# FFN gate product by seven quarter products instead of eight, with the weight sums formed and split on VectorE

**Profiler page.** How to read it: one execution, slowest core, us unless ns; L and a number is a source line. 1 busy time by engine, 2 the same in 40 slices (tenths; PEclk the granted TensorE clock), 3 DMA queues, 4 the chain that set the end, 5 groups by cost and what they waited for, 6 DMA issues and landing times.

```text
span 2617.1 us, 31979 instructions
## 1 busy us (share of the span) xinstructions
PE 2602.7 (99%) x11804; PEld 2118.9 (81%) x11804; DVE 893.4 (34%) x1585; ACT 1117.8 (43%) x1635; POOL 1131.0 (43%) x478
## 2 busy tenths in 40 slices
PE   9999999999999999999999999999999999999999
PEld 7888887878877788888888888878888778888887
DVE  4223136751345332221132231458423453322210
ACT  5333235843546443332243332467445464433321
POOL 5444444455432344444444444444544324444443
PEclk9999999999999999999999999999999999999999
DMA  5333624423323223332333322243233222333322
GB/s 163 96 96 98 221 88 120 108 89 105 108 64 99 86 91 98 96 98 96 97 103 96 96 93 97 88 127 102 85 109 100 71 91 89 98 96 97 99 89 77
DMA packets 258614, 263.01 MB, mean 100 GB/s; under 512 B 9574, under 2 KB 243174, under 8 KB 258518
## 3 DMA queue, kind: packets, MB, share of 16 engines
q1 hardware_dynamic: 253178, 251.65, 31.2%
q10 hardware_dynamic: 5340, 10.02, 1.2%
HBM read 252.25 MB, written 10.57 MB: 100 GB/s over the span
## 4 chain that ended last, share of the span: by engine, by line
PE 95%; DVE 3%; ACT 1%; DMA 1%; issue 0%; SPq 0%; ACTq 0%; POOL 0%; DVEq 0%; POOLq 0%
PE ps L1382 29%; PE ps L1386 29%; PE ps L1387 29%; PE ps L1622 1%; PE ps L1680 1%; PE ps L1695 1%; PE ps L1640 1%; PE ps L1644 1%; PE ps L1645 1%; DVE scan L1195 1%; DVE scan L1187 1%; DVE u_parts L1160 0%; DVE scan L1192 0%; PE ps L1565 0%; PE ps L1569 0%; PE ps L1570 0%
## 5 line engine op out<-in xcount | busy, mean ns | idle before, releaser
L547 POOL TENSOR_TENSOR wlo<-raw,whi 128x1024 fp32r<-128x1024 f32 x466 | 1129.6, 2428 | 1464.7 <-ACT whi L571 1464.5
L1382 PE MATMUL ps<-h_lo,whi 128*128 128x512 f32 x2272 | 887.5, 391 | 4.8 <-DVE y L1127 4.6
L1387 PE MATMUL ps<-h_hi,wlo 128*128 128x512 f32 x2272 | 885.2, 390 | 0.0
L1386 PE MATMUL ps<-h_hi,whi 128*128 128x512 f32 x2272 | 885.1, 390 | 0.0
L571 ACT ACTIVATE whi<-raw 128x1024 fp32r<-128x1024 f32 x466 | 489.1, 1054 | 733.8 <-PE ps L1382 697.6
L1382 PEld LDWEIGHTS ps<-h_lo,whi 128*128 128x128 f32 x2272 | 427.2, 188 | 99.7 <-issue 10.6
L1387 PEld LDWEIGHTS ps<-h_hi,wlo 128*128 128x128 f32 x2272 | 427.0, 188 | 89.0
L1386 PEld LDWEIGHTS ps<-h_hi,whi 128*128 128x128 f32 x2272 | 427.2, 188 | 88.1
L1382 PE MATMUL ps<-act_lo,whi 128*128 128x512 f32 x704 | 274.0, 389 | 0.0
L1387 PE MATMUL ps<-act_hi,wlo 128*128 128x512 f32 x704 | 273.9, 389 | 0.0
L1386 PE MATMUL ps<-act_hi,whi 128*128 128x512 f32 x704 | 273.9, 389 | 0.0
(11 more groups left out here) (192 smaller groups left out, 2571.0 us busy)
## 6 DMA issues: line engine op xcount, KB each, us to landing
raw<-in_w_in SPq DMA_DIRECT2D x124, 512.0 KB
raw<-in_w_gate SPq DMA_DIRECT2D x88, 512.0 KB
raw<-in_w_up SPq DMA_DIRECT2D x88, 512.0 KB
raw<-in_w_down SPq DMA_DIRECT2D x80, 512.0 KB
rel_band<-rel_rows ACTq DMA_DIRECT2D x1, 8192.0 KB, 39.4
raw<-in_w_up_b SPq DMA_DIRECT2D x16, 512.0 KB
raw<-in_w_out SPq DMA_DIRECT2D x16, 512.0 KB
raw<-in_w_up_a SPq DMA_DIRECT2D x16, 384.0 KB
```

The source lines that it names most:

```text
L547: nc.gpsimd.tensor_tensor(wlo[:, s, :], raw[:, s, :], whi[:, s, :].bitcast(F32), ALU.subtract).then_inc(lo_made, 1)
L1382: ins = pe.matmul(ps[:, b, :], w_hi, x_lo, start=start, stop=False)
L1386: pe.matmul(ps[:, b, :], w_hi, x_hi, start=False, stop=False)
L1387: return pe.matmul(ps[:, b, :], w_lo, x_hi, start=False, stop=stop)
```

**Old kernel.**

| | before |
|---|---|
| time, median of 3 runs | 2618.78 us (2617.11 to 2621.09) |
| time of the profiled execution | 2617.1 us |
| span of the profile | 2617.1 us |
| TensorE matmuls: busy, instructions | 2602.7 us (99%), 11804 |
| VectorE busy | 893.4 us (34%) |
| ScalarE busy | 1117.8 us (43%) |
| GpSimd busy | 1131.0 us (43%) |
| DMA, mean | 100 GB/s |
| chain that ended last, share on TensorE | 95% |

**Computes.**

```python
D_MODEL, SEQ, DEPTH = 1024, 512, 2
D_FF = 2816          # 22 tiles of 128
def swiglu(h, w_gate, w_up, w_down):
    return (jax.nn.silu(h @ w_gate) * (h @ w_up)) @ w_down

for l in range(DEPTH):
    x = x + 0.5 * swiglu(rms_norm(x, norm_ffn1[l]), ffn1_w_gate[l], ffn1_w_up[l], ffn1_w_down[l])
    x = x + mixing_block(x)          # w_in, recurrence, attention, w_up_a, w_up_b, w_out
    x = x + 0.5 * swiglu(rms_norm(x, norm_ffn2[l]), ffn2_w_gate[l], ffn2_w_up[l], ffn2_w_down[l])
```

**Modification.** Tiles 0 and 1 of gate and up stay a turn as before. The gate tiles 2 to 21 are computed in five units of four tiles. The 512 x 1024 weight block of a unit and the 1024 x 512 activations are each cut in four quarters, and the unit's product is formed as seven quarter products (Strassen in Winograd's form: A11 B11, A12 B21, S1 T1, S2 T2, S3 T3, S4 B22, A22 T4) instead of eight. A quarter product has 24 matmuls of 256 moving columns. The sums of weights S1 to S4 are formed by VectorE in float32, rounded by ScalarE, and their low parts are subtracted by VectorE; the three plain quarters keep their low parts on GpSimd. The sums of activations T1 to T4 are formed once per FFN (`tees`), and rounded on ScalarE ahead of `rstd`. The seven results are combined by VectorE and ScalarE out of PSUM. The up product stays as it was, four chunks per unit. The splitting of `act` moves to the last unit. The weight quarters of a gate unit get buffers of their own outside the ring, and the loops over turns are written out.

```diff
+HALF = S // 2
+FIRST = 2
+UNITS = (KF - FIRST) // 4
+PARTS = 7
+RING_A11, RING_S2, RING_A12, RING_S1, RING_S3, RING_S4, RING_A22 = range(PARTS)
+T1, T2, T3, T4 = range(4)
+GATE_BANKS = (0, 1, 2, 6, 0, 1, 2)
+UP_BANKS = ((4, 5), (3, 7))
...
@@ SyncE: loads @@
+                for unit in range(UNITS):
+                    j = 1 + 2 * unit
+                    if unit:
+                        sp.wait_ge(sum_lo, ((2 * l + f) * UNITS + unit) * 4)
+                        sp.wait_ge(lo_made, lows[0] - 4)
+                    else:
+                        sp.wait_ge(chunk_begun, AHEAD + ring_at(l, f) + (2 if behind_first else 1))
+                    held(1, w_a21[:, :], j + 1, 0)
+                    held(2, w_a22[:, :], j + 1, 1)
+                    held(0, w_a11[:, :], j, 0)
+                    held(3, w_a12, j, 1)
+                    lows[0] += 3
+                    for n in (j, j + 1):
+                        for a, b in G8:
+                            load(u_[:, bass.ds(l * KD + a, b - a), n * PAIR:(n + 1) * PAIR], (b - a, PAIR))
                 pairs(w_down, KF, l, 0, KD // 2, G22)
...
@@ GpSimd: low parts of the weights @@
+            def ffn():
+                plain(4)
+                for unit in range(UNITS):
+                    base = ring[0]
+                    lo(w_a11[:, :])
+                    ring[0] = base + RING_A12
+                    lo(w_a12)
+                    ring[0] = base + RING_A22
+                    lo(w_a22[:, :])
+                    plain(4)
+                plain((KD // 2) * len(G22))
+
...
@@ ScalarE @@
-                ring(ahead)
+                ring(ahead - 1)
+                for j in (T3, T2, T1, T4):
+                    act.wait_ge(t_made, C.next(t_made))
+                    nc.scalar.activation(t_hi[:, j, :, :], tf[:, j, :, :], ACT.Copy).then_inc(t_high, C.made(t_high))
                 rstd_from(4)
...
+                for unit in range(UNITS):
+                    last = unit == UNITS - 1
+                    rounded_sum(sums, 1, w_s1[:, :])
+                    act.wait_ge(product, C.next(product))
+                    nc.scalar.activation(s1, ps[:, GATE_BANKS[0], :], ACT.Copy
+                                         ).then_inc(bank_read[GATE_BANKS[0]], C.made(bank_read[GATE_BANKS[0]]))
+                    C.step(product, PARTS - 1)
+                    for b in GATE_BANKS[1:]:
+                        C.step(bank_read[b])
+                    rounded_sum(sums, 3, w_a21[:, :])
+                    rounded_sum(sums, 4, w_s2[:, :])
+                    act.wait_ge(gate_scaled, C.next(gate_scaled))
+                    silu(slice(0, 2), slice(0, HALF))
+                    rounded_held(2, w_a22[:, :])
+                    ring()
+                    act.wait_ge(gate_scaled, C.next(gate_scaled))
+                    silu(slice(2, 4), slice(HALF, S))
+                    ring()
+                    act.wait_ge(gate_scaled, C.next(gate_scaled))
+                    silu(slice(0, 2), slice(HALF, S))
+                    ring()
+                    act.wait_ge(gate_scaled, C.next(gate_scaled))
+                    silu(slice(2, 4), slice(0, HALF))
+                    ring()
...
@@ VectorE @@
+            def lo_sum(c, src):
+
+                dve.wait_ge(hi_made, c + 1)
+                nc.vector.tensor_tensor(wlo[:, c % SLOTS, :], src, whi[:, c % SLOTS, :].bitcast(F32), ALU.subtract
+                                        ).then_inc(sum_lo, C.made(sum_lo))
+
...
+            def tees(gain):
+
+                for t in range(KD):
+                    nc.vector.tensor_scalar(hx[:, t, :], x[:, t, :], gain(t), None, ALU.mult
+                                            ).then_inc(t_step, C.made(t_step))
+                dve.wait_ge(t_step, C.now(t_step))
+                b11, b12 = hx[:, 0:KD // 2, 0:HALF], hx[:, 0:KD // 2, HALF:S]
+                b21, b22 = hx[:, KD // 2:KD, 0:HALF], hx[:, KD // 2:KD, HALF:S]
+                nc.vector.tensor_tensor(tf[:, T3, :, :], b22, b12, ALU.subtract).then_inc(t_made, C.made(t_made))
+                dve.wait_ge(t_made, C.now(t_made))
+                nc.vector.tensor_tensor(tf[:, T2, :, :], tf[:, T3, :, :], b11, ALU.add
+                                        ).then_inc(t_made, C.made(t_made))
+                nc.vector.tensor_tensor(tf[:, T1, :, :], b12, b11, ALU.subtract).then_inc(t_made, C.made(t_made))
+                dve.wait_ge(t_made, C.now(t_made))
+                nc.vector.tensor_tensor(tf[:, T4, :, :], b21, tf[:, T2, :, :], ALU.subtract
+                                        ).then_inc(t_made, C.made(t_made))
+                t_low(T2, 2)
+
+            def t_low(j, made):
+
+                dve.wait_ge(t_high, C.now(t_high) + made)
+                nc.vector.tensor_tensor(t_lo[:, j, :, :], tf[:, j, :, :], t_hi[:, j, :, :].bitcast(F32), ALU.subtract
...
+                def sums_held(unit):
+
+                    for n in (1, 2, 0):
+                        dve.wait_ge(held_loaded[n], C.next(held_loaded[n], 16))
+                    nc.vector.tensor_tensor(w_s1[:, :], w_a21[:, :], w_a22[:, :], ALU.add
+                                            ).then_inc(sum_made, C.made(sum_made))
+                    dve.wait_ge(sum_made, C.now(sum_made))
+                    nc.vector.tensor_tensor(w_s2[:, :], w_s1[:, :], w_a11[:, :], ALU.subtract
+                                            ).then_inc(sum_made, C.made(sum_made))
+
+                def third_sum():
+                    nc.vector.tensor_tensor(w_a21[:, :], w_a11[:, :], w_a21[:, :], ALU.subtract
+                                            ).then_inc(sum_made, C.made(sum_made))
+
...
+                base = ring_at(l, f) + 4
+                for m in range(2):
+                    dve.wait_ge(for_dve, C.next(for_dve))
+                    nc.vector.tensor_tensor(gates4[:, m, :], ps[:, m, :], rstd, ALU.mult
+                                            ).then_inc(bank_read[m], C.made(bank_read[m]))
+                t_low(T1, 3)
+                sums_held(0)
+                t_low(T3, 1)
+                third_sum()
+                lo_sum(base + RING_S2, w_s2[:, :])
+                t_low(T4, 4)
+                C.step(t_high, 4)
+                for m in range(2):
+                    up_scaled(m, m, 2 + m)
+                for m in range(2):
+                    up_gated(m, m, 2 + m, C.next(silu_made))
+
+                for unit in range(UNITS):
+                    last = unit == UNITS - 1
+                    lo_sum(base + RING_S1, w_s1[:, :])
+                    dve.wait_ge(held_loaded[3], C.next(held_loaded[3], 16))
+                    nc.vector.tensor_tensor(w_s2[:, :], w_a12, w_s2[:, :], ALU.subtract
+                                            ).then_inc(sum_made, C.made(sum_made))
+                    lo_sum(base + RING_S3, w_a21[:, :])
+
+                    p1, p6, p2, p5, p7, p3, p4 = GATE_BANKS
+
...
+                    dve.wait_ge(product, C.next(product))
+                    dve.wait_ge(bank_read[p1], C.next(bank_read[p1]))
+                    added(u2, p6, s1).then_inc(bank_read[p6], C.made(bank_read[p6]))
+                    lo_sum(base + RING_S4, w_s2[:, :])
+                    dve.wait_ge(product, C.next(product))
+                    added(gates4[:, first, left], p2, s1).then_inc(bank_read[p2], C.made(bank_read[p2]))
+                    dve.wait_ge(bank_read[p2], C.now(bank_read[p2]))
+                    scaled(first, left)
+                    if (l, f, unit) == (0, 0, 0):
+                        dve.wait_ge(rel_stored, 16)
+                    dve.wait_ge(product, C.next(product))
+                    added(u4, p5, u2).then_inc(bank_read[p5], C.made(bank_read[p5]))
+                    dve.wait_ge(product, C.next(product))
+                    dve.wait_ge(bank_read[p5], C.now(bank_read[p5]))
+                    added(gates4[:, second, right], p7, u4)
+                    added(u2, p7, u2).then_inc(bank_read[p7], C.made(bank_read[p7]))
+                    dve.wait_ge(bank_read[p7], C.now(bank_read[p7]))
+                    scaled(second, right)
+                    dve.wait_ge(product, C.next(product))
+                    added(gates4[:, first, right], p3, u4).then_inc(bank_read[p3], C.made(bank_read[p3]))
+                    dve.wait_ge(bank_read[p3], C.now(bank_read[p3]))
+                    scaled(first, right)
+                    dve.wait_ge(product, C.next(product))
+                    added(gates4[:, second, left], p4, u2).then_inc(bank_read[p4], C.made(bank_read[p4]))
+                    dve.wait_ge(bank_read[p4], C.now(bank_read[p4]))
+                    scaled(second, left)
+                    base += UNIT_CHUNKS
+                    silus = C.next(silu_made, 4)
+                    if last:
+                        act_low(0, 9)
+                    else:
+                        sums_held(unit + 1)
+                        third_sum()
+                    for n, banks in enumerate(UP_BANKS):
```

(115 more changed lines are left out.)

183 lines of the change are left out of this document (113 added, 70 removed).

**Outcome.** The kernel needs nearly the same time, 0.48% more.

| | before | after |
|---|---|---|
| time, median | 2618.62 us (2617.11 to 2621.09, 4 runs) | 2631.57 us (2628.65 to 2633.01, 4 runs) |
| ratio | | 1.0048, 95% interval 1.0033 to 1.0062 |
| span of the profiled execution | 2617.1 us | 2628.8 us |
| gate-up stages of the four FFNs, first to last matmul | 961.3 us | 972.7 us |

The change makes the kernel slower by 13 us. The two traces differ by 11.7 us, and 11.4 us of that lie in the gate-up stages (241.7, 239.9, 239.9 and 239.9 us before; 249.8, 240.7, 243.0 and 239.3 us after, from the starts of the matmuls).

A forecast was written before the change was run, and what follows sets the result against it. The prediction took TensorE to bound the FFN; 2618.8 us, less 29 saved in the gate products, plus 16 of waits at the FFN starts, gave 2606 us, range 2585 to 2640.

The forecast's parts named there:

- What a quarter matmul takes: TensorE's gate products: a 256-column matmul takes 121 ns, its weight load hidden, so 20.3 us a unit instead of 21.7.
- The saving: Gate products of the 20 units: 1.4 to 1.5 us saved in each, 29 us in all.
- The rival on the slower side: Gate products: weight load not fully hidden, 135 ns a matmul, 22.7 us a unit, about 2654 us; chance of slower 0.27.
- Steady units run without stalls: Units of 42 us away from FFN starts: VectorE about 26 us, quarters prepared some three ahead, so no stalls.
- The start of each FFN: Before the second quarter product: VectorE and ScalarE need 28 to 30 us, TensorE waits about 4 us, four times, 16 us.

**Why the prediction was wrong.**

The main cause of the measured outcome: at the start of each FFN, the activation sums, the reciprocal norm and the first unit's weight sums stand in one series on VectorE and ScalarE, 26.5 us long at the second FFN, and TensorE runs out of work before it ends. This costs 44 us over four starts, and the 20 units' gate products give back 33. With the order at the starts alone changed, so that the first weight sums do not stand behind the norm, and all work kept, the kernel took 2617.99 us against 2631.57 as changed and 2618.69 before; some 33 us of the 44 were still lost then. With the activation sums left out it took 2604.86 us, and 19 us were still lost.

**What a quarter matmul takes: right.** The forecast took half of the columns plus 14 ns, 121 ns, and argued from the transposes that a weight load hides beside 256 columns. Measured: 120 ns, 20.15 us for a unit's gate product where 20.3 had been said; it was 21.8 us before. The saving was 33 us, not 29. The rival on the slower side, 135 ns a matmul, did not happen: the kernel became slower by another way.

**Steady units run without stalls: right.** Units 2 to 5 of all four FFNs took 20.15 us for the gate and 21.79 us for the up product each, though VectorE's busy share went from 34 to 53%. In one such unit of the second FFN it was busy for 29 us of 42, where 26 had been reckoned.

**The start of each FFN: the step that failed.** The forecast put TensorE's wait ahead of the second quarter product at about 4 us, four times, 16 us. The place was right and this term of the sum was too small by nearly three: the starts cost 16, 9.2, 11.5 and 7.8 us, 44 in all. The forecast had estimated that the low part of S2, the weight sum which that product needs, would be ready 28 to 30 us behind an FFN's start, where TensorE could use it after 24.7; it was ready after 32.3 us at the second FFN, and after 42.8 at the first. Four things stand behind the difference:

- Two of the operations in the series took 3.3 us and not 1.2, as they met a GpSimd subtraction: 4.2 us at each start. At the second start this is the difference between the lower end of the forecast, 28, and 32.3 us. The forecast had costed every 128x1024 operation at twice the mean of a 128x512 row. That row's form has two durations already in the kernel before (min/median/max in ns), and its mean of 794 hid them:

```profile
L1015 DVE TENSOR_TENSOR tmp<-tmp,gate x88: 680/684/2884, 35.0 to 2491.5; 128x512 f32<-128x512 f32 x88
```

- All four starts were treated as alike. In the first FFN, x comes from HBM, and the sum of the squares is split only at 27.5 us, 18 us behind TensorE's first matmul of the FFN, where it is 5.8 us at the second. The same series therefore ends 15.6 us late there, not 4. At the third it begins after 7.9 us, and the second quarter product starts 34.6 us behind the start.
- Clock: the granted clock falls to its lower level, 1.2 GHz of 2.4, behind the waits (0.87 over the first unit's gate at the second FFN). The forecast had no such term. With TensorE kept busy by transposes during the waits of the second to fourth start the clock stayed full, and the three gate-up stages became 3 us shorter in all. It is a small part; most of the half-speed time fell on the first quarter product, which the second would have waited for anyway.
- The series was summed, but what stood in it without need was not asked. Leaving out the activation sums altogether left 19 us of loss: in that trace the rounding of A11, the weight quarter of the first quarter product, stood behind the norm and the SiLU, and TensorE sums the norm only 16 us into the second FFN. Leaving out only the scalings (3.2 us at the first start, 5.4 at the others, 19 in all) gave 8.4 us, less than half: the norm came 1.5 us earlier, not 5.4, and held what follows.

**The wait that the trace names is not the cause.** Three quarters of the waiting for low parts of weights, 23.7 of 31.5 us, was for GpSimd's low part of A11. With A11 rounded first, that wait went to zero, the waits for VectorE rose to 34.8 us, and the kernel took 2635.7 us: the first quarter product was early, the second started where it had, and as TensorE had now stood still for 4.6 to 6.5 us directly ahead of it, it ran at half clock, which is 5.4 us of what the stages grew.

What the runs do not settle: how much of the 6 to 7 us that a start still loses in the better order (13 us at the first) is VectorE's meeting with GpSimd and how much its plain amount of work; why the third start's series begins 2 us later than the second's. No kernel without GpSimd's subtractions in that stretch was tried.

**What to carry to other kernels.**

A change that trades TensorE work for VectorE work is paid in steady state by the slowest engine's share, but at every entry of the loop by the length of the series that must be done before the first product. Write this series down for each entry by itself, the first above all, compare its end with the time at which TensorE arrives, and ask of each wait in VectorE's program whether what stands behind it needs it. Cost an operation by the minimum and maximum of its rows, not by their mean alone.

When the trace names a releaser, look at which wait would come next: a wait taken away ahead of a later one of the same chain gives nothing.

**What the runs showed of the hardware.**

A weight load of 128x128 hides beside a matmul of only 256 columns: matmuls with their own load each start 120 ns apart, where those of 512 columns start 226 to 227 ns apart. That is 6.6 ns more than half.

VectorE with two SBUF inputs and a GpSimd subtraction do not share time here but exclude each other: 1.22 us becomes 3.2 to 3.4 us, and the other way round GpSimd's 2.40 us became 3.36 us where VectorE's work was under way first (in the kernel without activation sums). The eight scalings, which have one SBUF tensor input and a column of gains, are held up as well: 3.24 us at the first FFN, where no GpSimd operation ran beside them, 5.44 us beside one and 7.59 us beside two (with A11 rounded first).

The clock's granted level fell to half during or within 2 us after each of TensorE's waits of 3.3 to 11.8 us ahead of the first quarter product. It fell again behind waits of 2.0 and 2.1 us ahead of the second one, at the second and third start, but not behind one of 2.3 us at the fourth. At the second to fourth start it stayed full when the waits were filled with transposes. A quarter product at half clock costs nothing when the next one waits anyway: the filling gave back 1.5 us at the second and third start, where the second quarter product too had been slowed, and nothing at the fourth, where only the first had been.
